# Merging three attention groups one block earlier, with the output scaled as it leaves PSUM, in an eight-core hybrid decoder layer

## The chip, the cores and the metric

The kernel runs on one Trainium2 chip with 8 cores. Every core runs the same program on its own prompt and its own 4 of the 32 sample tokens, and no core waits for another. The metric is the device time of the slowest core in microseconds (us), as the median of several runs.

## The reference, cut to what matters

One layer of a decoder: three groups of dilated sliding-window attention (windows 128, 512, 2048; dilations 1, 4, 16; 8 heads of 64) and an RWKV-7 branch read the same normalised input, then come a projection and a SwiGLU FFN. What the change touches is how the three groups' outputs are merged:

```python
for g, (window, dilation) in enumerate(A_GROUPS):
    q, k, v = (t.reshape(Bn, T, A_HEADS, HEAD_DIM) for t in a_parts[3 * g:3 * g + 3])
    q, k = rope(q, pos), rope(k, pos)
    o, lse = dilated_window_prompt(q, k, v, window, dilation)   # softmax(q k / 8) v, m + log(den)
    outs.append(o)
    lses.append(lse)
alpha = jax.nn.softmax(jnp.stack(lses, axis=0), axis=0)[..., None]
o_a = jnp.sum(alpha * jnp.stack(outs, axis=0), axis=0).reshape(Bn, T, A_WIDTH)
```

## The kernel before, in words

The program has stages that end in a barrier of all engines: norm and transpose of the input, attention, RWKV, projections and FFN. The attention stage handles the 2048 tokens of each group as 16 blocks of 128 queries (NB = 16), 48 blocks in all (NQ): blocks 0 to 15 are the group with dilation 16, blocks 16 to 31 the one with dilation 4, blocks 32 to 47 the one with dilation 1. A block's un-normalised output, its 8 row sums and its 8 row maxima form a row tile of 528 columns. For blocks 0 to 31 the row tile is stored to DRAM (num_scr). For blocks 32 to 47 the rows of the same tokens of both earlier groups are loaded beside the own row (tile t_nr, 128 x 3 x 528), and the three are merged.

The work is a software pipeline written out by hand. Each engine has a function with a loop over an iteration t: B_tensor for TensorE, B_vector for VectorE, B_scalar for ScalarE, B_pool for GpSimd, B_sync for SyncE, whose queue issues the DMAs (B_pool's issues weight loads). Engines work strictly in the order of these loops and meet through counting semaphores. In iteration t:

- TensorE projects q of block t (L477, 8 matmuls), computes the scores of block t - 1 in two halves (L507, L514), transposes the second half of the probabilities of block t - 2 (L527), projects k, transposes the merged rows of block t - 4 (L565), projects v, transposes the first half of the probabilities of t - 1, multiplies probabilities and values of block t - 2 (L540, into the PSUM bank M1_, waits for the k rotation of block t), and transposes q (L551) and k (L554) of block t.
- VectorE rotates q of block t (L736, L737), finishes the merge of block t - 4 (B_merge3_vec: L783, L788), takes the row maxima of t - 1, first half (L751, L753), starts the merge of t - 3 (B_merge1_vec: L759, L763), takes the second half's maxima, rotates k (L736, L737), goes on with the merge of t - 3 (B_merge2_vec: L768, L770, L772, L774, L777), and copies the output of block t - 2 from M1_ into the row tile (L892). In iterations 36 to 39, as in two other stretches, a product and a reduction for the sample tokens follow (L814, L816). Iterations 44 and 45 end with the small operations of the samples' softmax (B_sample1_vec, B_sample2_vec), iteration 49 with B_sample3_vec.
- ScalarE copies transposed probabilities (L649), takes the exponentials of block t - 1 (L640, two halves), between them those of the merge weights of t - 3 (L660) and the copy of the transposed merged rows (L666), copies v (L676), and q and k transposed (L683).
- GpSimd adds the two halves of the rotation of q (L706) and of k (L708; L711 where K is an output), and multiplies the two loaded rows of block t - 3 by their weights (L717, twice).
- SyncE stores rows (L431), output tiles (L407), the merged rows of t - 4 (L445), and loads the rows of block t (L454). The loads of blocks 32 and 33 stand in iteration 33, behind a wait for all row stores, the last of which (block 31) is issued in the same iteration. From block 35 on, the load waits until block t - 3 is merged (signal oq), since there are three row tiles. In iteration 32 GpSimd's queue issues four loads of the next stage's weights (L728, L729). In iteration 40 SyncE issues the loads of the samples' V cache.

In iteration 48 TensorE has 24 matmuls for the samples (L591). Merged rows of block 47 go out in iteration 51, and the stage ends when that store has landed.

```python
                if 2 * NB <= t - 3 < NQ:
                    B_merge2_vec(v, t - 3)
                if 0 <= t - 2 < NQ:
                    v.wait_ge(*BP.to("PV", t - 2))
                    v.tensor_copy(out=nr[(t - 2) % 3][:, 0, 0:512], in_=pb[M1_]).then_inc(*BV.by("O", t - 2))
```

Of the kernel before, what the change touches and what calls it, by code (L numbers as in the profile page):

```python
# [8 lines left out]
ALU = mybir.AluOpType  # L9
# [5 lines left out]
NB = 16  # L15
# [66 lines left out]
def build(tables):  # L82
# [55 lines left out]
    with ExitStack() as st:  # L138
# [175 lines left out]
        NQ = 3 * NB  # L314
# [70 lines left out]
        def h8(ap):  # L385
            return ap.rearrange("p (h e) -> p h e", h=8)
# [264 lines left out]
        def B_scalar(a):  # L651
            for t in range(NQ + 5):
                if 0 <= t - 2 < NQ:
                    B_PT_act(a, t - 2, 1)
                if 0 <= t - 1 < NQ:
                    B_exp_act(a, t - 1, 0)
                b = t - 3
                if 2 * NB <= b < NQ:
                    a.wait_ge(*BV.to("dm", b))
                    a.activation(out=wq[:], in_=dm[:], func=AF.Exp, scale=0.125).then_inc(*BA.by("wq", b))  # L660
                b = t - 4
                if 2 * NB <= b < NQ:
# [34 lines left out]
        def B_pool(p):  # L697
# [3 lines left out]
            for t in range(NQ + 4):  # L701
                if t < NQ:
# [6 lines left out]
                    if kept(t):  # L709
                        p.wait_ge(d_kv[t % 2], 16 * stores_before(t, t % 2))  # L710
                        p.tensor_tensor(out=kv32[t % 2][:, 0, :], in0=t1k[:], in1=t2k[:], op=ALU.add).then_inc(*BG.by("k32", t))  # L711
                b = t - 3
                if 2 * NB <= b < NQ:
                    p.wait_ge(*BV.to("mw", b))
                    for i in range(1, 3):
# [23 lines left out]
        def B_max_vec(v, b, u):  # L739
            c0 = key0(b)  # L740
            row = nr[b % 3]
            v.wait_ge(*BP.to("S", b, u))
            if u == 0 and b >= 3:
                if b - 3 < 2 * NB:
                    v.wait_ge(d_nr[b % 3], 16 * rows_before(b, b % 3))
                else:
                    v.wait_ge(*BV.to("oq", b - 3))
            if u == 0 and b >= 2:
                v.wait_ge(*BA.to("exp", b - 2, 1))
            sc = ps[:, (4 + 2 * u) * 512:(6 + 2 * u) * 512].rearrange("p (e j k) -> p e j k", e=2, j=2)  # L750
            v.tensor_reduce(out=row[:, 0, 520 + 4 * u:524 + 4 * u].rearrange("p (j e) -> p e j", e=2), in_=sc[:, :, :, c0:256], axis=AX.X, op=ALU.max).then_inc(*BV.by("max", b, u))  # L751
            v.wait_ge(*BV.to("max", b, u))
            v.tensor_scalar(out=nm[b % 2][:, 4 * u:4 * u + 4], in0=row[:, 0, 520 + 4 * u:524 + 4 * u], scalar1=-0.125, scalar2=None, op0=ALU.mult).then_inc(*BV.by("nm", b, u))  # L753
# [11 lines left out]
        def B_merge2_vec(v, b):  # L765
# [7 lines left out]
            v.wait_ge(*BV.to("rden", b))  # L773
            v.tensor_tensor(out=wq[:], in0=wq[:], in1=dsum[:].unsqueeze(1).broadcast_to([128, 3, 8]), op=ALU.mult).then_inc(*BV.by("mw", b))  # L774
            v.wait_ge(*BV.to("mw", b))
            x_ = h8(row[:, 0, 0:512])
            v.tensor_tensor(out=x_, in0=x_, in1=wq[:, 0, :].unsqueeze(2).broadcast_to([128, 8, 64]), op=ALU.mult).then_inc(*BV.by("mg0", b))  # L777

        def B_merge3_vec(v, b):
            row = nr[b % 3]  # L780
            v.wait_ge(*BG.to("mg", b, 1))
            v.wait_ge(*BV.to("mg0", b))
            v.tensor_tensor(out=row[:, 0, 0:512], in0=row[:, 0, 0:512], in1=row[:, 1, 0:512], op=ALU.add).then_inc(*BV.by("mg1", b))  # L783
            v.wait_ge(*BG.to("mg", b, 2))
            v.wait_ge(*BV.to("mg1", b))
# [77 lines left out]
        def B_vector(v):  # L863
            v.memset(PsT[:], 0.0).then_inc(*BV.by("PsT0"))
            for t in range(NQ + 5):
                k = t // NB
                if t < NQ:
# [4 lines left out]
                    if t:  # L872
                        v.wait_ge(*BG.to("qb", t - 1))
                    B_rope_vec(v, 128, pb[M0_], tab, t1q[:], t2q[:], "ropeq", t)
                if 2 * NB <= t - 4 < NQ:
                    B_merge3_vec(v, t - 4)
                if 0 <= t - 1 < NQ:
                    B_max_vec(v, t - 1, 0)
                if 2 * NB <= t - 3 < NQ:
                    B_merge1_vec(v, t - 3)  # L880
                if 0 <= t - 1 < NQ:
                    B_max_vec(v, t - 1, 1)
                if t < NQ:
# [1 line left out]
                    if t:  # L885
                        v.wait_ge(*(BG.to("k32", t - 1) if kept(t - 1) else BG.to("kb", t - 1)))
                    B_rope_vec(v, 128, pb[M1_], tab, t1k[:], t2k[:], "ropek", t)
                if 2 * NB <= t - 3 < NQ:
                    B_merge2_vec(v, t - 3)
                if 0 <= t - 2 < NQ:  # L890
                    v.wait_ge(*BP.to("PV", t - 2))
                    v.tensor_copy(out=nr[(t - 2) % 3][:, 0, 0:512], in_=pb[M1_]).then_inc(*BV.by("O", t - 2))  # L892
                if t < NQ and t % NB == 0:
                    B_sample_rope_vec(v, k)
                if t < NQ and 4 <= t % NB < 8:
# [2241 lines left out]
```

## Time and profile before

| what | value |
|---|---|
| median of 3 runs | 2299.3 us (2294.79 to 2306.11) |
| profiled execution, device time | 2296.74 us |
| its span on the slowest core (core 1) | 2295.2 us |
| spans of the 8 cores | 2270.5 to 2295.2 us |
| busy share: TensorE, VectorE, ScalarE, GpSimd | 88%, 55%, 44%, 27% |
| mean granted TensorE clock, core 1 | 0.935 |

The table gives the whole run; all times below are of core 1, counted from the start of its span. The attention stage ends at about 637 us; the blocks with a merge run from about 410 us on. A share of busy time over the whole span says little about this stage, which lasts a tenth of it, so the rows further down are of single stretches.

### The profile page before, as it was taken

The numbers are of one execution on the slowest core, as the hardware profiler recorded it, in microseconds if no ns is written. First come the engines' busy times: TensorE is split into PE (matmuls) and PEld (weight loads), VectorE is DVE, ScalarE is ACT, GpSimd is POOL, SyncE is SP. The second block draws the span as 40 slices with busy tenths as digits, with TensorE's granted clock in tenths as the row PEclk, the third lists the DMA queues.
The fourth block names the chain that finished last, engine by engine and source line by source line (L and its number), as shares of the span: only waits on it lengthen the run. The fifth ranks groups of instructions, "written<-read, shape, count | busy, mean of one in ns | idle before, by whom it ended". The sixth has DMA issues, their size and how long they took to land.

```text
span 2295.2 us, 63713 instructions; the slowest of 8 cores (2270.5 to 2295.2 us)
## 1 busy us (share of the span) xinstructions
PE 2026.3 (88%) x22795; PEld 1153.8 (50%) x22795; DVE 1267.6 (55%) x2112; ACT 999.7 (44%) x2275; POOL 625.6 (27%) x793
## 2 busy tenths in 40 slices
PE   2789999887668999989999996799999999999998
PEld 1455444433234665556666665545444455555443
DVE  3565665787666887777878784443344422222222
ACT  4566676655445666556666653311222311111111
POOL 0344333343332443534344433101001121111000
PEclk9999999988878999989999996689999999999999
DMA  9832612631120001341010007450333365443232
GB/s 234 182 110 97 136 43 63 138 111 48 50 73 25 27 13 32 40 68 31 24 31 16 18 10 128 80 117 19 121 120 65 102 99 61 57 56 42 74 112 81
DMA packets 152175, 169.64 MB, mean 74 GB/s; under 512 B 74524, under 2 KB 120220, under 8 KB 151232
## 3 DMA queue, kind: packets, MB, share of 16 engines
q1 hardware_dynamic: 66848, 122.27, 16.7%
q0 software_dynamic: 85024, 43.29, 15.4%
q8 instruction: 194, 3.18, 0.5%
q14 instruction: 109, 0.89, 0.1%
HBM read 157.95 MB, written 50.88 MB: 91 GB/s over the span
## 4 chain that ended last, share of the span: by engine, by line
PE 71%; DVE 10%; issue 8%; ACT 4%; DMA 4%; POOL 3%; DVEq 0%; SPq 0%; ACTq 0%; POOLq 0%
PE ps L1303 27%; PE ps L2867 13%; PE ps L2745 8%; PE ps L2910 7%; PE ps L477 6%; DVE t_nr L751 3%; PE ps L2730 2%; POOL t_kb L708 2%; DMA t_Axst<-x 1%; ACT t_Pq L640 1%; PE ps L1434 1%; PE ps L507 1%; DMA num_scr<-t_nr 1%; PE ps L2514 1%; DVE t_t2k L737 1%
## 5 line engine op out<-in xcount | busy, mean ns | idle before, releaser
L1303 PE MATMUL ps<-t_hc,t_Wr 128*128 128x512 bf16 (+1 forms) x864 | 211.8, 391 | 24.0 <-DMA t_bo<-bo 15.1
L477 PE MATMUL ps<-t_W,t_hT 128*128 128x512 bf16 x768 | 194.1, 404 | 5.9 <-ACT t_Vr L676 2.1
L2969 DVE TENSOR_TENSOR t_actT<-t_sgl,ps 128x410 bf16<-128x410 f32 (+1 forms) x110 | 64.1, 582 | 233.8 <-PE ps L2867 233.8
L640 ACT ACTIVATE t_Pq<-ps,t_nm 128x256 bf16<-128x256 f32 (+1 forms) x384 | 158.8, 440 | 49.3 <-DVE t_mx L759 23.3
L2867 PE MATMUL ps<-t_hF,t_WG 128*128 128x410 bf16 (+1 forms) x880 | 170.9, 336 | 1.0 <-DMA t_WG<-w_gate 0.9
L2867 PE MATMUL ps<-t_hF,t_WU 128*128 128x410 bf16 (+1 forms) x880 | 170.9, 336 | 0.6 <-DMA t_WU<-w_up 0.6
L2910 PE MATMUL ps<-t_Wd,t_actT 128*128 128x512 bf16 (+1 forms) x748 | 161.8, 379 | 0.0
L2919 ACT ACTIVATE t_sgl<-ps 128x410 f32<-128x410 f32 (+1 forms) x110 | 56.4, 513 | 240.1 <-PE ps L2867 240.1
L649 ACT COPY t_Pk<-ps 128x1024 bf16<-128x1024 bf16 (+1 forms) x96 | 82.4, 858 | 146.3 <-PE ps L527 146.3
L2053 DVE TENSOR_TENSOR t_NW<-ps,t_NW 128x512 bf16<-128x512 f32 x128 | 88.4, 690 | 91.3 <-ACT t_NW L1968 61.9
L1303 PEld LDWEIGHTS ps<-t_hc,t_Wr 128*128 128x128 bf16 (+1 forms) x864 | 79.0, 100 | 117.8 <-issue 39.2
L1303 PE MATMUL ps<-t_NW,t_Lt 64*64 64x128 bf16 (+1 forms) x2560 | 107.8, 228 | 30.2 <-issue 8.5
L477 PEld LDWEIGHTS ps<-t_W,t_hT 128*128 128x128 bf16 x768 | 91.8, 126 | 78.8 <-issue 27.9
L2745 PE MATMUL ps<-t_hc,t_Wg 128*128 128x512 bf16 x512 | 122.3, 394 | 3.5 <-SPq L162 3.5
L2867 PEld LDWEIGHTS ps<-t_hF,t_WU 128*128 128x128 bf16 x880 | 85.2, 97 | 68.7 <-issue 1.0
L2867 PEld LDWEIGHTS ps<-t_hF,t_WG 128*128 128x128 bf16 x880 | 85.0, 97 | 68.2 <-issue 1.3
L2910 PEld LDWEIGHTS ps<-t_Wd,t_actT 128*128 128x128 bf16 (+1 forms) x748 | 72.5, 97 | 89.1 <-issue 0.9
L1303 PEld LDWEIGHTS ps<-t_NW,t_Lt 64*64 64x64 bf16 x2560 | 84.7, 116 | 53.7 <-issue 50.8
L706 POOL TENSOR_TENSOR t_qb<-t_t1q,t_t2q 128x512 bf16<-128x512 f32 x48 | 64.5, 1344 | 166.8 <-DVE t_t2q L737 166.8
L1975 ACT CAST t_Lt<-ps 128x512 bf16<-128x512 f32 x160 | 94.7, 592 | 26.0 <-PE ps L1303 26.0
L708 POOL TENSOR_TENSOR t_kb<-t_t1k,t_t2k 128x512 bf16<-128x512 f32 x48 | 60.8, 1267 | 164.0 <-DVE t_dm L768 73.5
L1968 ACT CAST t_NW<-ps 128x512 bf16<-128x512 f32 x128 | 74.9, 585 | 70.3 <-PE ps L1303 69.6
(401 smaller groups left out, 4332.7 us busy)
## 6 DMA issues: line engine op xcount, KB each, us to landing
t_hc<-hT_scr SPq DMA_DIRECT2D x12, 1024.0 KB, 8.7
kv_p<-t_kv SPq DMA_DIRECT2D x21, 512.0 KB, 2.6
num_scr<-t_nr SPq DMA_DIRECT2D x32, 264.0 KB, 3.0
t_nr<-num_scr SPq DMA_DIRECT2D x16, 528.0 KB, 3.9
t_Axst<-x SPq DMA_DIRECT2D x16, 512.0 KB, 12.2
t_Rx<-x SPq DMA_DIRECT2D x16, 512.0 KB, 4.9
x_scr<-t_Rx SPq DMA_DIRECT2D x16, 512.0 KB, 2.9
t_Yx<-x_scr SPq DMA_DIRECT2D x16, 512.0 KB, 4.1
```

What stands on the lines that cost most here:

```text
L477: ins = pe.matmul(pb[M1_ if j == 1 else M0_], lhsT=hT[:, kc, tok0:tok0 + d * 127 + 1:d], rhs=W3[k % 2][j][:, kc, :], start=(kc == 0), stop ...
L640: ins = a.activation(out=Pq[u][:, hh, c0:256], in_=pb[4 + 2 * u + hh % 2][:, hh // 2 * 256 + c0:hh // 2 * 256 + 256], func=AF.Exp, scale=0 ...
L649: a.copy(out=Pk[u][:, :, k0:2, :], in_=pbh[T0_].rearrange("p (h k q) -> p h k q", h=4, k=2)[:, :, k0:2, :]).then_inc(*BA.by("PT", b, u))
L708: p.tensor_tensor(out=kb[t % 2][:], in0=t1k[:], in1=t2k[:], op=ALU.add).then_inc(*BG.by("kb", t))
L751: v.tensor_reduce(out=row[:, 0, 520 + 4 * u:524 + 4 * u].rearrange("p (j e) -> p e j", e=2), in_=sc[:, :, :, c0:256], axis=AX.X, op=ALU.ma ...
L1303: return pe.matmul(out, lhsT=lhsT, rhs=rhs, start=start, stop=stop, skip_group_check=True)
L1968: a.copy(out=NW[:, :, 0, :], in_=S01[:, :, 0, :]).then_inc(*DA.by("N", p, k))
L1975: a.copy(out=Lt[:].rearrange("p g t -> p (g t)"), in_=S2[:, :]).then_inc(*DA.by("L", p, k))
L2053: return v.tensor_tensor(out=out, in0=in0, in1=in1, op=op)
L2745: ins = pe.matmul(pb[j], lhsT=W[:, kc, c0:c0 + 128], rhs=src[:, kc, :], start=(kc == 0), stop=(kc == nk - 1), skip_group_check=True)
L2867: ins = pe.matmul(pb[2 * (k % 2) + j][:, 0:n_], lhsT=W[f % 2][:, kc, :], rhs=hF[:, kc, hc0:hc0 + n_], start=(kc == 0), stop=(kc == 7), ski ...
L2910: ins = pe.matmul(pb[4 + 2 * (q % 2) + hf][0:nrow(i), :], lhsT=actT[:, f, i * 128:i * 128 + nrow(i)], rhs=Wd[:, f, hf * 512:(hf + 1) * 512 ...
```

## The change

The merge of block b is begun in iteration b + 2 instead of b + 3 on VectorE, ScalarE and GpSimd. The own output of a merged block is no longer copied from PSUM and then scaled in SBUF: one VectorE operation reads it from PSUM, multiplies it by its weight and writes it into the row tile. The two additions of the merge (B_merge3_vec) move from behind the q rotation of iteration b + 4 to the end of iteration b + 3. ScalarE's exponential of the weights now also waits for GpSimd's second product of the block before, and the first maxima of a block wait for the output of the block three before instead of its merge. TensorE's transpose of the merged rows stays in iteration b + 4, and SyncE's function is unchanged.

```diff
--- before.py
+++ after.py
@@ -654,9 +654,11 @@
                     B_PT_act(a, t - 2, 1)
                 if 0 <= t - 1 < NQ:
                     B_exp_act(a, t - 1, 0)
-                b = t - 3
+                b = t - 2
                 if 2 * NB <= b < NQ:
                     a.wait_ge(*BV.to("dm", b))
+                    if b > 2 * NB:
+                        a.wait_ge(*BG.to("mg", b - 1, 2))
                     a.activation(out=wq[:], in_=dm[:], func=AF.Exp, scale=0.125).then_inc(*BA.by("wq", b))
                 b = t - 4
                 if 2 * NB <= b < NQ:
@@ -709,7 +711,7 @@
                     if kept(t):
                         p.wait_ge(d_kv[t % 2], 16 * stores_before(t, t % 2))
                         p.tensor_tensor(out=kv32[t % 2][:, 0, :], in0=t1k[:], in1=t2k[:], op=ALU.add).then_inc(*BG.by("k32", t))
-                b = t - 3
+                b = t - 2
                 if 2 * NB <= b < NQ:
                     p.wait_ge(*BV.to("mw", b))
                     for i in range(1, 3):
@@ -744,7 +746,7 @@
                 if b - 3 < 2 * NB:
                     v.wait_ge(d_nr[b % 3], 16 * rows_before(b, b % 3))
                 else:
-                    v.wait_ge(*BV.to("oq", b - 3))
+                    v.wait_ge(*BV.to("O", b - 3))
             if u == 0 and b >= 2:
                 v.wait_ge(*BA.to("exp", b - 2, 1))
             sc = ps[:, (4 + 2 * u) * 512:(6 + 2 * u) * 512].rearrange("p (e j k) -> p e j k", e=2, j=2)
@@ -773,13 +775,13 @@
             v.wait_ge(*BV.to("rden", b))
             v.tensor_tensor(out=wq[:], in0=wq[:], in1=dsum[:].unsqueeze(1).broadcast_to([128, 3, 8]), op=ALU.mult).then_inc(*BV.by("mw", b))
             v.wait_ge(*BV.to("mw", b))
-            x_ = h8(row[:, 0, 0:512])
-            v.tensor_tensor(out=x_, in0=x_, in1=wq[:, 0, :].unsqueeze(2).broadcast_to([128, 8, 64]), op=ALU.mult).then_inc(*BV.by("mg0", b))
+            v.wait_ge(*BP.to("PV", b))
+            v.tensor_tensor(out=h8(row[:, 0, 0:512]), in0=h8(pb[M1_]), in1=wq[:, 0, :].unsqueeze(2).broadcast_to([128, 8, 64]), op=ALU.mult).then_inc(*BV.by("O", b))
 
         def B_merge3_vec(v, b):
             row = nr[b % 3]
             v.wait_ge(*BG.to("mg", b, 1))
-            v.wait_ge(*BV.to("mg0", b))
+            v.wait_ge(*BV.to("O", b))
             v.tensor_tensor(out=row[:, 0, 0:512], in0=row[:, 0, 0:512], in1=row[:, 1, 0:512], op=ALU.add).then_inc(*BV.by("mg1", b))
             v.wait_ge(*BG.to("mg", b, 2))
             v.wait_ge(*BV.to("mg1", b))
@@ -872,12 +874,10 @@
                     if t:
                         v.wait_ge(*BG.to("qb", t - 1))
                     B_rope_vec(v, 128, pb[M0_], tab, t1q[:], t2q[:], "ropeq", t)
-                if 2 * NB <= t - 4 < NQ:
-                    B_merge3_vec(v, t - 4)
                 if 0 <= t - 1 < NQ:
                     B_max_vec(v, t - 1, 0)
-                if 2 * NB <= t - 3 < NQ:
-                    B_merge1_vec(v, t - 3)
+                if 2 * NB <= t - 2 < NQ:
+                    B_merge1_vec(v, t - 2)
                 if 0 <= t - 1 < NQ:
                     B_max_vec(v, t - 1, 1)
                 if t < NQ:
@@ -885,11 +885,13 @@
                     if t:
                         v.wait_ge(*(BG.to("k32", t - 1) if kept(t - 1) else BG.to("kb", t - 1)))
                     B_rope_vec(v, 128, pb[M1_], tab, t1k[:], t2k[:], "ropek", t)
-                if 2 * NB <= t - 3 < NQ:
-                    B_merge2_vec(v, t - 3)
-                if 0 <= t - 2 < NQ:
+                if 2 * NB <= t - 2 < NQ:
+                    B_merge2_vec(v, t - 2)
+                elif 0 <= t - 2 < NQ:
                     v.wait_ge(*BP.to("PV", t - 2))
                     v.tensor_copy(out=nr[(t - 2) % 3][:, 0, 0:512], in_=pb[M1_]).then_inc(*BV.by("O", t - 2))
+                if 2 * NB <= t - 3 < NQ:
+                    B_merge3_vec(v, t - 3)
                 if t < NQ and t % NB == 0:
                     B_sample_rope_vec(v, k)
                 if t < NQ and 4 <= t % NB < 8:
```

## Rows read from the trace of the kernel before

**Rows 1.** Windows: busy us and count of PE, PEld, DVE, ACT, POOL; then clock, DMA share, GB/s

```profile
439.00:547.00 108.00, 87.02 (x638) 41.66 (x639) 86.90 (x152) 60.79 (x174) 44.70 (x32) 0.87 0.27 84
226.00:383.00 157.00, 144.03 (x1147) 76.43 (x1145) 101.59 (x158) 105.63 (x325) 48.35 (x40) 1.00 0.33 81
```

**Rows 2.** Timeline of one block, 500.9 to 514.5 us: start, duration

```profile
500.87 0.69 DVE L736 TENSOR_TENSOR t_t1q<-ps,t_rope 128x512 f32<-128x512 f32 x1 [2.36 <-PE ps L477]
...
502.08 0.68 DVE L783 TENSOR_TENSOR t_nr<-t_nr 128x512 f32<-128x512 f32 x1
...
502.93 1.51 DVE L788 TENSOR_TENSOR t_oq<-t_nr 128x512 bf16<-128x512 f32 x1 [0.17 <-PE ps L527]
...
504.61 1.22 DVE L751 TENSOR_REDUCE t_nr<-ps 128x4 f32<-128x1024 f32 x1 [0.17 <-PE ps L477]
...
508.01 0.69 DVE L736 TENSOR_TENSOR t_t1k<-ps,t_rope 128x512 f32<-128x512 f32 x1
...
509.44 1.27 POOL L708 TENSOR_TENSOR t_kb<-t_t1k,t_t2k 128x512 bf16<-128x512 f32 x1 [5.56 <-DVE t_dm L768]
...
510.86 0.69 DVE L777 TENSOR_TENSOR t_nr<-t_nr,t_wq 128x512 f32<-128x512 f32 x1
510.90 2.55 POOL L717 TENSOR_TENSOR t_nr<-t_nr,t_wq 128x512 f32<-128x512 f32 x2 [0.18 <-DVE t_wq L774]
...
511.24 3.10 PE L477 MATMUL ps<-t_W,t_hT 128*128 128x512 bf16 x8
...
514.52 0.69 DVE L736 TENSOR_TENSOR t_t1q<-ps,t_rope 128x512 f32<-128x512 f32 x1 [2.37 <-PE ps L477]
```

**Rows 3.** VectorE's and GpSimd's operations on whole rows: min/median/max ns

```profile
L892 DVE COPY t_nr<-ps x48: 677/692/694, 103.0 to 622.8; 128x512 f32<-128x512 f32 x48
...
L777 DVE TENSOR_TENSOR t_nr<-t_nr,t_wq x16: 691/692/1625, 429.7 to 629.0; 128x512 f32<-128x512 f32 x16
...
L717 POOL TENSOR_TENSOR t_nr<-t_nr,t_wq x32: 1034/1487/1554, 429.8 to 630.6; 128x512 f32<-128x512 f32 x32
```

**Rows 4.** Sample products of iterations 36 to 39: busy us, mean ns

```profile
L814 DVE TENSOR_TENSOR t_prods<-t_Kc,t_qbc 128x512 f32<-128x512 f32 x4 | 3.7, 930 | 0.0
...
L816 DVE TENSOR_REDUCE t_SCs<-t_prods 128x8 f32<-128x512 f32 x4 | 2.7, 685 | 0.4
```

**Rows 5.** Timeline around the first merge, 410 to 433 us

```profile
410.13 0.69 DVE L736 TENSOR_TENSOR t_t1q<-ps,t_rope 128x512 f32<-128x512 f32 x1 [2.27 <-PE ps L477]
...
412.65 0.21 DVE L753 TENSOR_SCALAR t_nm<-t_nr 128x4 f32<-128x4 f32 x1
...
415.00 1.27 SPq L454 DMA_DIRECT2D t_nr<-num_scr  x2
...
425.00 0.18 DVE L759 TENSOR_REDUCE t_mx<-t_nr 128x8 f32<-128x24 f32 x1 [2.83 <-DMA t_nr<-num_scr]
...
433.00 0.69 DVE L736 TENSOR_TENSOR t_t1q<-ps,t_rope 128x512 f32<-128x512 f32 x1 [1.97 <-PE ps L477]
```

**Rows 6.** DMA issues to 440 us, then from 440 us: median to landing

```profile
t_nr<-num_scr SPq DMA_DIRECT2D x4, 528.0 KB, 11.0
...
t_nr<-num_scr SPq DMA_DIRECT2D x12, 528.0 KB, 3.7
```

**Rows 7.** Timeline: starts of iterations 44, 46 and 47, and a sample transpose of 45

```profile
541.81 0.69 DVE L736 TENSOR_TENSOR t_t1q<-ps,t_rope 128x512 f32<-128x512 f32 x1 [2.38 <-PE ps L477]
...
570.63 0.34 PE L581 MATMUL ps<-t_ident,t_Ps 32*128 32x32 f32 x3 [2.80 <-DVE t_Ps L838]
...
573.92 0.69 DVE L736 TENSOR_TENSOR t_t1q<-ps,t_rope 128x512 f32<-128x512 f32 x1 [2.53 <-PE ps L477]
...
586.34 0.69 DVE L736 TENSOR_TENSOR t_t1q<-ps,t_rope 128x512 f32<-128x512 f32 x1 [1.15 <-PE ps L477]
```

**Rows 8.** Chain that ended last: the samples' matmuls, and the stage's last store

```profile
607.98 11.07 PE ps L591 x24
...
634.66 2.23 DMA oaT_scr<-t_oaT
```

## The prediction

> **What bounds the kernel now.** All engines stop at the end of the attention stage, so what counts is how early it ends: 34.66 + 2.23 past 600 us, 636.9 [rows 8]. I read the windows first. With a merge VectorE is busy for 86.9 of 108 us, more than in blocks without (101.6 of 157), TensorE for 87.0, and its granted clock averages 0.87 instead of 1.00 [rows 1]: no engine is full, so a loop through several engines sets the pace. The timeline of one block shows it [rows 2]. From q rotation to q rotation it takes 514.52 - 500.87 = 13.65 us:
>
> - VectorE, rotation of q to first maxima, the two additions of the old merge between them: 3.74
> - first maxima to rotation of k: 3.40
> - rotation of k, two operations, to the start of GpSimd's addition of k: 1.43
> - GpSimd's addition, then to the next q projection: 1.80
> - projection at the lower clock (3.10 of it) and the hand-over to VectorE: 3.28
>
> VectorE waits only 2.37 us in it, for that projection. So whatever stands on VectorE between the projection of q and the rotation of k costs its full time. What follows the rotation of k fits into the return path through GpSimd and TensorE.
>
> The timeline around the first merge shows a second bound [rows 5]. VectorE waits 2.83 us for loaded rows, until 425.00. They were issued only at 415.00, as the last row store had to land first, and took some 10 us; the four row loads issued before 440 us have a median of 11.0 us, the twelve after it 3.7 [rows 6]. The bulk loads of weights are in flight until then.
>
> **The change part by part.**
>
> *Additions moved to the end of the block.* The stretch from rotation to maxima loses 504.61 - 502.08 = 2.53 us [rows 2], the two additions with the two waits of 0.17 beside them. The loop becomes 13.65 - 2.53 = 11.1 us, or 9.9 if the projection runs at the upper clock (about 1.2 less).
>
> Those waits: an operation that needs the one just before starts 0.17 us after its end (L788), while L783 starts less than that after the rotation's. The Trainium skill's VectorE: DVE Perf Modes, section The DRAIN you can't avoid, says that a semaphore between VectorE operations costs nothing extra. By that rule the 0.17 of the maxima (1.7 us in ten blocks) would not come back; the row shows it as idle time, and I count it.
>
> *Copy and product become one.* A PSUM copy and an SBUF product of 0.69 us each become one operation; starts lie 0.60 apart, so VectorE saves 0.6 per block. The new operation's price isn't in the trace: below, the copy's 0.68 [rows 3]; above, the old product's longest, 1.63, when GpSimd was at work. The rotation has the same shape and sources, PSUM and a broadcast SBUF operand, and takes 0.69 [rows 2]: I take that. The 48 copies from PSUM never exceeded 0.694, though GpSimd was multiplying beside at least some, so reading PSUM is no burden there [rows 3].
>
> The Trainium skill's GPSIMD Engine Reference, section Key points, says that GpSimd contends with VectorE instructions that have two SBUF inputs. By it the new operation is never held. Held every time it would add 0.9 us a block.
>
> *VectorE's own load.* At the block's end its order is now weights, product, two additions. Counting from the rotation of q: maxima at 1.2, rotation of k at 4.6, new product at 7.5 (510.86 - 508.01 further on), first addition at 8.1. GpSimd multiplies at the same time, 1.03 us each undisturbed, 2.55 for the pair here [rows 2, 3]. Additions of two SBUF rows can be held: L788 took 1.51 beside GpSimd's q addition, against 0.69 alone. With one or both held, the last ends between 10.2 and 11.2; the next rotation can start at about 10.9. Both loops (11.1 cold, 9.9 warm; VectorE 10.5 to 11.2) then lie close together, and I take **10.9 us** a block, 2.75 less. At the upper clock TensorE needs 9.4 (144.0 us busy in 157 without a merge, some 9 a block, plus four transposes), ScalarE 60.8/108 x 13.65 = 7.7: neither binds.
>
> *Iterations 36 to 39* add a product and a reduction for the samples on VectorE [rows 4]. So far they hid in its wait; with VectorE the bound they show. A mean of 0.93 contains waiting for GpSimd, so 0.69 + 0.69 less overlap: 1.2 a block, **12.1**.
>
> *First merge one block earlier.* Its wait for the rows moves from iteration 35 to 34, and the rows don't come earlier: SyncE's order is the same, and the store of block 31 still precedes the load. VectorE reaches the merge at 412.65 [rows 5] and stands until 425.00: 12.4 us instead of 2.8. From there iteration 34 goes on as 35 did, so the q rotation of iteration **35** starts at 433.0, where that of 36 did. A whole block is lost at first; it comes back one block late or not at all.
>
> *Other waits.* ScalarE's weights wait for GpSimd's second product of the block before, which ends some 8 us sooner: nothing. Behind it stand the merged rows' copy and the second half of the exponentials. The product waits for the values' matmuls, which follow the rotation of k (5.9) and end by about 7: nothing, or 0.2. The row load of block t on SyncE now waits for a merge that ends at 10.8 of iteration t, and its rows are needed at 2.7 of iteration t + 2: 13.7 us for a landing of 3.7 [rows 6]. The merge used to allow some 29. GpSimd's queue has no DMA behind the moved products after iteration 32. TensorE's transpose of merged rows finds them ready.
>
> *Iterations 44 and 45.* They took 573.92 - 541.81 = 32.1 us [rows 7]. In 44 TensorE waits for ScalarE, which now comes earlier: 13.1. In 45 the next projection stands behind a transpose of VectorE's sample weights (570.63), and those are now behind the two additions: 15.9, only half a microsecond less. Sum 29.0.
>
> *The end.* From the rotation of 47 to the samples' matmuls it took 607.98 - 586.34 = 21.6 us [rows 7, 8]; no additions ahead of the last maxima: 17.8. From the matmuls' end (619.05) to the last landing it took 17.8. One merge fewer hangs behind: block 47's product comes right after its values, then additions 1.5, sample operations 1.9, additions 1.5, transpose, copy and store about 3.6: 12.0.
>
> **The sum**, from 433.0: iteration 35 10.9, 36 to 39 48.4, 40 to 43 43.6 gives 535.9 for the start of 44 (before: 541.8); 44 and 45 29.0, 46 10.9 gives 575.8 (before: 586.3); plus 17.8, 11.1 and 12.0 gives **616.7**, against 636.9. That is **20.2 us** off: 5.9 up to iteration 44 (ten shorter blocks would give more, but the first wait takes one whole block back), 3.1 in 44 and 45, 1.5 in 46, 3.8 to the samples' matmuls, 5.8 behind them. Nothing behind the barrier changes. Against the profiled execution (2296.7 device, 2295.2 span) 2276.5; the median of the runs lies 2.6 higher: **2279**. A measurement of this kernel can tell about 0.5%, 11.5 us, from no change.
>
> **Rivals.**
>
> *A: the pace falls only to 12.* The new product is held by GpSimd too (+0.9) and the clock stays low, so ten blocks cost 1.1 more each: 20.2 - 11 = 9 off, **2290**. For it: the longest product of 1.63. Against: copies from PSUM that were never held [rows 3]. 0.11.
>
> *B: slower, by late row loads.* A wait for loaded rows takes the additions' place in every block from the twelve loads after 440 us. It decides once landings exceed 13.7 us, and would have to reach 16.3 each to cost 31 us, the gain and 11.5 more. At 17, twelve times 3.3 is 40: **2319**. For it: 11.0 as a median ahead of 440 us. Against: 3.7 after [rows 6]. 0.03.
>
> *C: the first wait is mostly avoided*, were the row store and load to land sooner: 10 more off, **2269**. Against: in iteration 33 nothing of their order is changed. 0.04.
>
> *D: shorter blocks also keep TensorE's clock up* (9.9 a block by that loop) and GpSimd never holds the additions (VectorE below 10), 1.0 less in the six blocks without sample work: 6 more off, **2273**. For it: a clock of 1.00 in the stretch where blocks came at 9.8 [rows 1]. Against: L788 held for 0.8 us in rows 2. 0.10.
>
> **How the numbers follow.** Forecast 0.72 (2274 to 2286), A 0.11, B 0.03, C 0.04, D 0.10. The range takes in 10.5 to 11.6 a block (4 less, 7 more), iterations 44 and 45 unchanged (3 more), and A: 2268 to 2291. Faster by over 0.5%: forecast, C, D, 0.86 less 0.01 for the edge: 0.85. Within 0.5%: A and that edge, 0.12. Slower: B, 0.03.
>
> **What the profile after would show.** L777 reads PSUM at 0.69 us, L892 only 32 times. The wait for loaded rows stands once, 12 us long, in iteration 34, and the rotation of 35 starts at 433. Blocks 40 to 43 lie 10.9 apart, 36 to 39 12.1, with VectorE not waiting for the q projection; an L783 or L788 of 1.4 sits beside L717. The granted clock of the merge blocks rises from 0.87. The stage ends near 617. I am wrong if blocks stay above 12, if more merges wait for DMA, or if a later stage gives the time back.

## The result, and the profile after

| | before | after |
|---|---|---|
| median of 6 runs | 2300.2 us | 2277.5 us |
| ratio, 95% interval | | 0.9905 (0.9885 to 0.9924) |
| profiled execution, device time | 2296.7 us | 2269.2 us |
| slowest core, span | core 1, 2295.2 us | core 5, 2267.7 us |
| rotation of q of iteration 33 to the last store's landing | 235.5 us | 214.3 us |

The change takes 22.7 us off by the medians and 21.8 by the ratio; 2279 was forecast for the median. Some executions of every kernel here have cores of one half of the chip slowed by several per cent; the medians count them, the ratios leave them out, and where they were many (the third and fourth experiment) the profiled execution's time is given and not the median.

The last line of the table measures the stage from one fixed event, since the start of iteration 33 itself differs by up to 6 us between cores. It is about a tenth of the span; the whole attention stage, whose first output is copied at 103.0 [rows 3], is nearer a quarter. The line shortens by 21.2 us, about what the medians and the ratio give. On all eight cores it is 231.7 to 236.2 us before (median 236.1) and 211.3 to 214.6 after (median 214.2).

No later stage gives anything back: from the landing to the end of the span it takes 1634.8 to 1658.3 us before, by core, and 1642.5 to 1652.2 after. On the two slowest cores these are 1658.3 and 1652.2, so the profiled executions differ by 27.5 us, 6.1 more than the stage. Cores of one execution differ by more than that there, and no part of the change accounts for it.

Two windows of core 5 after the change, of the four blocks with sample products and the four after them; the columns are those of [rows 1]:

```profile
443.50:490.80 47.30, 41.21 (x320) 19.86 (x318) 42.42 (x77) 30.69 (x88) 20.18 (x16) 0.93 0.24 69
490.80:532.50 41.70, 38.23 (x322) 19.14 (x320) 37.16 (x69) 30.49 (x88) 20.09 (x16) 1.00 0.50 143
```

VectorE is now busy 37.2 of 41.7 us, what is missing being gaps of 0.1 to 0.5 us, mostly behind its own results, and the granted clock is back at 1.00 in blocks 40 to 43 and at 0.93 in the four with sample products; before, the same blocks had 0.88 and 0.87.

One block of the timeline, which answers to [rows 2]:

```profile
501.26 0.68 DVE L738 TENSOR_TENSOR t_t1q<-ps,t_rope 128x512 f32<-128x512 f32 x1
...
502.46 1.21 DVE L753 TENSOR_REDUCE t_nr<-ps 128x4 f32<-128x1024 f32 x1
...
505.84 0.69 DVE L738 TENSOR_TENSOR t_t1k<-ps,t_rope 128x512 f32<-128x512 f32 x1
...
507.27 1.27 POOL L710 TENSOR_TENSOR t_kb<-t_t1k,t_t2k 128x512 bf16<-128x512 f32 x1 [3.33 <-DVE t_dm L770]
...
508.73 2.49 POOL L719 TENSOR_TENSOR t_nr<-t_nr,t_wq 128x512 f32<-128x512 f32 x2 [0.18 <-DVE t_wq L776]
508.75 0.69 DVE L779 TENSOR_TENSOR t_nr<-ps,t_wq 128x512 f32<-128x512 f32 x1 [0.17 <-DVE t_wq L776]
...
509.25 1.89 PE L477 MATMUL ps<-t_W,t_hT 128*128 128x512 bf16 x8 [0.18 <-ACT t_Vr L678]
509.36 0.95 DVE L785 TENSOR_TENSOR t_nr<-t_nr 128x512 f32<-128x512 f32 x1
...
510.49 1.27 DVE L790 TENSOR_TENSOR t_oq<-t_nr 128x512 bf16<-128x512 f32 x1 [0.17 <-DVE t_nr L785]
...
511.69 0.68 DVE L738 TENSOR_TENSOR t_t1q<-ps,t_rope 128x512 f32<-128x512 f32 x1
```

From q rotation to q rotation it is 10.43 us. The maxima follow the rotation after 1.20 us, with no addition between. The q rotation has no idle time in front of it any more: the projection of TensorE begins at 509.25 and takes 1.89 us instead of 3.10, so it is there before VectorE is. Both additions now stand beside GpSimd's two products, and they are held: they take 0.95 and 1.27 us instead of 0.68. The second starts at 510.49 and ends at 511.76, 0.54 us behind the end of GpSimd's second product at 511.22. The first starts at 509.36, while a product runs that began at 508.73. The trace gives the two products as one piece; if the first took its shortest time of 1.03 us [rows 3], it ended at 509.76, by estimate, and the addition 0.55 us behind it.

The first merge, which answers to [rows 5]:

```profile
409.89 0.69 DVE L738 TENSOR_TENSOR t_t1q<-ps,t_rope 128x512 f32<-128x512 f32 x1 [2.27 <-PE ps L477]
...
412.42 0.20 DVE L755 TENSOR_SCALAR t_nm<-t_nr 128x4 f32<-128x4 f32 x1
425.14 0.18 DVE L761 TENSOR_REDUCE t_mx<-t_nr 128x8 f32<-128x24 f32 x1 [12.53 <-DMA t_nr<-num_scr]
...
433.06 0.69 DVE L738 TENSOR_TENSOR t_t1q<-ps,t_rope 128x512 f32<-128x512 f32 x1 [2.42 <-PE ps L477]
```

VectorE is ready at 412.6 and idle for 12.53 us, until the rows of block 32 have landed; the rotation of iteration 35 starts at 433.06. Forecast were 12.4 us and 433.0. This is the slowest core: iteration 34 takes 19.6 to 23.2 us on the eight cores, against 9.3 before.

The fused product and the second addition, by line (minimum, median, maximum in ns), beside [rows 3]:

```profile
L779 DVE TENSOR_TENSOR t_nr<-ps,t_wq x16: 690/691/693, 429.9 to 605.1; 128x512 f32<-128x512 f32 x16
```

```profile
L790 DVE TENSOR_TENSOR t_oq<-t_nr x16: 691/1276/1346, 442.2 to 611.0; 128x512 bf16<-128x512 f32 x16
```

The fused product, with one PSUM and one SBUF input, took 690 to 693 ns in all 16 cases, though GpSimd multiplied beside it. The addition, with two SBUF inputs, is held in most.

The end of the chain, which answers to [rows 8]:

```profile
590.82 11.10 PE ps L591 x24
...
604.73 0.19 DVE t_wq L776
...
606.82 0.06 DVE t_oq L790
...
608.79 1.01 DVE t_uo L855
...
610.95 0.70 DVE t_oq L790
...
612.63 0.59 ACT t_oaT L668
613.29 2.21 DMA oaT_scr<-t_oaT
```

From the samples' matmuls' end (601.92) to the last landing (615.50) it is 13.6 us instead of 17.8.

### The profile page after: what moved, and what is told of

Its sections match the earlier page's. It is cut to its first block, busy times and chain, and to the rows that moved or that the text cites. A ratio compares the mean times of both kernels' runs of the same rounds, so it can differ in the third digit from the quotient of the medians.

```text
span 2267.7 us, 63712 instructions; the slowest of 8 cores (2248.5 to 2267.7 us)
## 1 busy us (share of the span) xinstructions
PE 2010.6 (89%) x22795; PEld 1152.8 (51%) x22795; DVE 1252.9 (55%) x2096; ACT 999.5 (44%) x2275; POOL 618.9 (27%) x793
## 4 chain that ended last, share of the span: by engine, by line
PE 68%; DVE 11%; issue 8%; ACT 4%; DMA 4%; POOL 3%; DVEq 0%; SPq 0%; ACTq 0%; POOLq 0%
PE ps L1305 26%; PE ps L2869 13%; PE ps L2747 8%; PE ps L2912 7%; PE ps L477 4%; DVE t_nr L753 3%; PE ps L2732 2%; POOL t_kb L710 2%; DMA t_Axst<-x 1%; ACT t_Pq L640 1%; PE ps L1436 1%; PE ps L2516 1%; DMA num_scr<-t_nr 1%; DVE t_t2k L739 1%; DVE t_t1k L738 1%
## 5 line engine op out<-in xcount | busy, mean ns | idle before, releaser
L477 PE MATMUL ps<-t_W,t_hT 128*128 128x512 bf16 x768 | 186.7, 392 | 7.2 <-ACT t_Vr L678 3.1
L649 ACT COPY t_Pk<-ps 128x1024 bf16<-128x1024 bf16 (+1 forms) x96 | 82.5, 859 | 139.5 <-PE ps L527 139.5
## 6 DMA issues: line engine op xcount, KB each, us to landing
t_Axst<-x SPq DMA_DIRECT2D x16, 512.0 KB, 12.5
```

Source lines behind the costliest of these rows:

```text
L477: ins = pe.matmul(pb[M1_ if j == 1 else M0_], lhsT=hT[:, kc, tok0:tok0 + d * 127 + 1:d], rhs=W3[k % 2][j][:, kc, :], start=(kc == 0), stop ...
L649: a.copy(out=Pk[u][:, :, k0:2, :], in_=pbh[T0_].rearrange("p (h k q) -> p h k q", h=4, k=2)[:, :, k0:2, :]).then_inc(*BA.by("PT", b, u))
```

## The experiments

The starts of the q rotations give the length of each iteration. This table was worked out from the timelines of the slowest core of each kernel's profile, in us; the last column runs from the rotation of iteration 33 to the last store's landing:

```
kernel                      34     35    36-39   40-43        44     45     46    47 to end   from 33
before (core 1)             9.3   13.6   13.6    13.6         15.7   16.5   12.4   50.6        235.5
after (core 5)             23.2   10.4   11.8    10.43        12.2   15.9   10.6   44.3        214.3
e1_adds_last (5)            9.3   13.5   12.3    10.9 (13.6)  12.8   16.4   11.0   51.9        219.7
e2_adds_first (2)          23.4   13.3   13.6    13.7         15.4   16.6   12.2   44.1        242.7
e3_two_ops (6)             24.4   11.3   12.7    11.3 (11.9)  13.4   16.8   11.7   45.0        228.1
e4_rows_early (5)           9.7   10.4   11.8    10.43        12.2   15.9   10.6   44.3        200.9
e5_before_rows_early (7)    9.3    9.9   13.8    13.7         15.7   16.5   12.4   50.6        232.9
e6_loads_late (4)          23.4   10.4   13.6    12.0         13.4   15.9   10.5   46.5        231.2
e8_rows_early_pool_add (5)  9.7   10.1   11.2    10.3         11.6   16.5   10.1   44.0        196.7
```

A figure in brackets is the longest block where one or two stood out of the four; the blocks of e6 are unequal, 11.8 to 16.0 in 36 to 39 and 10.7 to 13.1 in 40 to 43, and its means are rough.

**e1_adds_last: the additions' place alone.** The kernel before, with the additions last in an iteration; the merge isn't begun earlier and copy and product stay apart.

```diff
@@ B_vector
-                if 2 * NB <= t - 4 < NQ:
-                    B_merge3_vec(v, t - 4)
                 if 0 <= t - 1 < NQ:
                     B_max_vec(v, t - 1, 0)
...
                 if 0 <= t - 2 < NQ:
                     v.wait_ge(*BP.to("PV", t - 2))
                     v.tensor_copy(out=nr[(t - 2) % 3][:, 0, 0:512], in_=pb[M1_]).then_inc(*BV.by("O", t - 2))
+                if 2 * NB <= t - 4 < NQ:
+                    B_merge3_vec(v, t - 4)
@@ B_merge_pe
-            t = b + 4
+            t = b + 5
```

ScalarE's copy and SyncE's store of the merged rows follow one iteration later too, and as in the change the maxima wait for the output of three blocks before and the weights for GpSimd's second product.

> The kernel before with one part of the change only: the two additions of a merge stand at the end of an iteration, the merge is not begun earlier, copy and product stay two operations (the transpose and the store of merged rows come an iteration later). If the place of the additions sets the pace, blocks 40 to 43 fall from 13.65 to about 11.0 us, 36 to 39 to 12.4, the wait for loaded rows stays 2 to 3 us in iteration 35, and the whole comes to about 2277 us. If instead starting the merge earlier or fusing the copy is what shortened the blocks, they stay above 12.5 and the time near 2295.

Measured: 2277.6 us, ratio 0.992 (0.989 to 0.995). Blocks 40 and 41 take 10.9 us, 36 to 39 12.3. VectorE's second addition and q rotation in the timeline of core 5:

```profile
491.11 1.28 DVE L790 TENSOR_TENSOR t_oq<-t_nr 128x512 bf16<-128x512 f32 x1 [0.17 <-PE ps L477]
492.31 0.68 DVE L738 TENSOR_TENSOR t_t1q<-ps,t_rope 128x512 f32<-128x512 f32 x1
...
502.39 0.92 DVE L790 TENSOR_TENSOR t_oq<-t_nr 128x512 bf16<-128x512 f32 x1 [0.53 <-PE ps L477]
503.24 0.68 DVE L738 TENSOR_TENSOR t_t1q<-ps,t_rope 128x512 f32<-128x512 f32 x1
...
516.87 0.69 DVE L738 TENSOR_TENSOR t_t1q<-ps,t_rope 128x512 f32<-128x512 f32 x1 [2.62 <-PE ps L477]
```

The rotation at 503.24 has no wait in front of it, as in the changed kernel. By the whole program's time, moving the additions alone can't be told from the whole change. By the stage it gives most of it: from iteration 33 on it takes 213.2 to 219.8 us on the eight cores, 216.3 in the median, so 19.8 of the 21.9 us that the change takes off by the cores' medians. It keeps the short wait for rows (iteration 35 at 13.5) but has half a microsecond more in a block and a longer end, 51.9 instead of 44.3 us.

Block 42 took 13.6 us on this core and 13.1 on another, with VectorE waiting 2.62 us for the projection (at 516.87). Two more lines of that block show where this began:

```profile
510.19 0.58 ACT L668 COPY t_oaT<-ps 128x512 bf16<-128x512 bf16 x1 [2.06 <-DMA oaT_scr<-t_oaT]
...
513.23 3.46 PE L477 MATMUL ps<-t_W,t_hT 128*128 128x512 bf16 x8 [1.70 <-ACT t_Vr L678]
```

ScalarE couldn't overwrite the tile of merged rows, because its store, issued at 499.02 behind the samples' V cache loads, took 11.1 us to land. So ScalarE's copy of v came late, the projection waited 1.70 us for it, and then took 3.46 us instead of 1.89, at a granted clock of 0.88 in this block against 1.00 in the two before.

**e2_adds_first: the additions' place undone.** The changed kernel, with the additions back ahead of the first maxima.

```diff
@@ B_vector, against the changed kernel
                     B_rope_vec(v, 128, pb[M0_], tab, t1q[:], t2q[:], "ropeq", t)
+                if 2 * NB <= t - 3 < NQ:
+                    B_merge3_vec(v, t - 3)
...
-                if 2 * NB <= t - 3 < NQ:
-                    B_merge3_vec(v, t - 3)
                 if t < NQ and t % NB == 0:
```

> The changed kernel with the two additions put back between the rotation of q and the first maxima, still of a merge begun one block earlier and with the fused product. If their place sets the pace, blocks 36 to 43 take 12.9 to 13.7 us again, VectorE waits for the projection of q again, and since the 12 us wait for rows stays, the time is 2298 to 2303 us, no better than before the change. If the fused product is what counts, blocks stay below 11 and the time near 2279.

Measured: 2303.3 us, ratio to the kernel before 1.001 (0.998 to 1.004). The timeline of VectorE:

```profile
500.14 0.68 DVE L785 TENSOR_TENSOR t_nr<-t_nr 128x512 f32<-128x512 f32 x1
500.99 1.50 DVE L790 TENSOR_TENSOR t_oq<-t_nr 128x512 bf16<-128x512 f32 x1 [0.17 <-PE ps L527]
502.42 1.21 DVE L753 TENSOR_REDUCE t_nr<-ps 128x4 f32<-128x1024 f32 x1
...
512.69 0.69 DVE L738 TENSOR_TENSOR t_t1q<-ps,t_rope 128x512 f32<-128x512 f32 x1 [3.29 <-PE ps L477]
```

Blocks 40 to 43 are back at 13.5 to 13.8 us, and VectorE waits 2.95 to 3.29 us in each for the projection of q (3.29 in the line above): it does less work than before the change, and only waits longer. So the fused product and the earlier start of the merge don't shorten a block while the additions lie on the loop. What the earlier start gives at the end (44.1 instead of 50.6 us) it loses in the first wait (23.4 instead of 9.3 in iteration 34): from iteration 33 on it takes 242.7 us, 7.2 more than before the change. The whole program's time can't tell these 7 us from no change, as its interval reaches from 5 us less to 9 more.

**e3_two_ops: the fusion undone.**

```diff
@@ B_merge2_vec, against the changed kernel
-            v.tensor_tensor(out=h8(row[:, 0, 0:512]), in0=h8(pb[M1_]), in1=wq[:, 0, :].unsqueeze(2).broadcast_to([128, 8, 64]), op=ALU.mult).then_inc(*BV.by("O", b))
+            v.tensor_copy(out=row[:, 0, 0:512], in_=pb[M1_]).then_inc(*BV.by("O", b))
+            v.wait_ge(*BV.to("O", b))
+            v.tensor_tensor(out=h8(row[:, 0, 0:512]), in0=h8(row[:, 0, 0:512]), in1=wq[:, 0, :].unsqueeze(2).broadcast_to([128, 8, 64]), op=ALU.mult).then_inc(*BV.by("mg0", b))
```

> The changed kernel with the output first copied from PSUM and then scaled in SBUF, by two VectorE operations. If VectorE alone bounds the blocks after the change, each of the blocks 40 to 43 takes 0.6 to 0.8 us more than the 10.43 of the changed kernel (11.1), and the time grows by 8 to 10 us to about 2286. If the loop through GpSimd and TensorE or ScalarE bounds them, the second operation hides: 10.4 to 10.6 a block and 2278 to 2280.

Measured: 2287.1 us in the profiled execution, a single one (changed kernel 2269.2 in its own). From iteration 33 on it takes 228.1 us, 13.8 more than the changed kernel, and 11.6 more by the cores' medians; 8 to 10 were expected. The timeline of VectorE:

```profile
507.10 0.69 DVE L738 TENSOR_TENSOR t_t1q<-ps,t_rope 128x512 f32<-128x512 f32 x1 [0.50 <-PE ps L477]
...
515.05 0.69 DVE L779 COPY t_nr<-ps 128x512 f32<-128x512 f32 x1 [0.17 <-DVE t_wq L776]
515.85 0.77 DVE L781 TENSOR_TENSOR t_nr<-t_nr,t_wq 128x512 f32<-128x512 f32 x1
516.53 1.53 DVE L787 TENSOR_TENSOR t_nr<-t_nr 128x512 f32<-128x512 f32 x1
```

and the second addition, by line:

```profile
L792 DVE TENSOR_TENSOR t_oq<-t_nr x16: 691/693/1277, 444.0 to 623.7; 128x512 bf16<-128x512 f32 x16
```

Blocks 42 and 43 take 11.29 us, 0.86 more than with one operation, with no wait for the projection of q and a clock of 1.00: VectorE bounds them. The wait of 0.50 in the first line stands once on this core, between block 40 (granted clock 0.79) and block 41 (0.92); no other block from 36 to 43 has one. With the additions out of the way, the fusion does count, and by more than the 0.6 us between two starts: the product must wait for the copy's result and starts 0.80 us behind it, and it reads two SBUF rows again and is held a little itself (0.77). The two additions only share their time otherwise: 1.53 and 0.69 us here, 0.95 and 1.27 in the changed kernel, 2.2 us in both. Between e1_adds_last, which has the same operations in another order, and the changed kernel the difference is 0.5.

**e4_rows_early: the first wait removed.** Blocks 32 to 35 merge the first 512 tokens. Their rows were stored by blocks 0 to 28; blocks 29 to 31 hold later tokens. So the loads of 32 and 33 needn't wait for the last three stores.

```diff
@@ B_sync, against the changed kernel
+                if t == 2 * NB - 1:
+                    for i in range(3):
+                        s.wait_ge(d_nr[i], 16 * rows_before(2 * NB - 3, i))
+                    for b in (2 * NB, 2 * NB + 1):
+                        tok = blk(b)[2]
+                        s.dma_start(out=nr[b % 3][:, 1:3, :], in_=num_d[:, tok:tok + 128, :].rearrange("g t c -> t g c")).then_inc(d_nin[b % 3], 16)
...
-                for b in ((2 * NB, t) if t == 2 * NB + 1 else (t,) if 2 * NB + 1 < t < NQ else ()):
+                for b in ((t,) if 2 * NB + 1 < t < NQ else ()):
```

> The changed kernel with the loaded rows of blocks 32 and 33 issued in iteration 31, behind the row stores of blocks 0 to 28 alone, which are all that those tokens need. If the 12 us wait in iteration 34 is the price of beginning the merge earlier, it is gone, the rotation of q follows 34 to 35 after 11 us instead of 21 to 23, and the time falls by 10 to 12 us to about 2266. If the wait only moves (to block 34's rows, which still wait for all stores, or to the weights' transfers), the fall is below 4 us: 2274 or more.

Measured: 2270.3 us in the profiled execution and 2261.2 in the fastest; ratio to the kernel before 0.985 (0.978 to 0.993), from these two. The two loads by line, and VectorE at the first merge and the one after it:

```profile
L431 SPq DMA_DIRECT2D t_nr<-num_scr x2: 380/514/648, 381.0 to 381.5; - x2
...
DMA to landing us min/median/max: 5.2/5.6/6.0
```

```profile
417.19 0.69 DVE L744 TENSOR_TENSOR t_t1q<-ps,t_rope 128x512 f32<-128x512 f32 x1 [1.53 <-PE ps L483]
...
419.83 0.17 DVE L767 TENSOR_REDUCE t_mx<-t_nr 128x8 f32<-128x24 f32 x1
```

The loads are issued at 381, 8 us ahead of the weights' loads (389.3), and land in 5.2 and 6.0 us; in the changed kernel they took 9.1 and 11.9. No DMA is waited for: iteration 34 takes 9.7 us, not 23.2, and every later one what it took after the change. From iteration 33 on 13.4 us are gone, somewhat more than the wait of 12.5. The wait didn't move to block 34's rows, whose load still stands behind all stores. The whole program's time shows less of this: the profiled execution isn't shorter than the changed kernel's (2269.2), since on its slowest core the stages behind took 1669.1 us instead of 1652.2. The gain is read from the stage, where all eight cores have it (200.6 to 201.5 us from iteration 33), and e8_rows_early_pool_add, which contains this edit, has it in the whole.

**e5_before_rows_early: the same loads in the kernel before.** The same edit, on the kernel before.

> The kernel before with the same early loads of the rows of blocks 32 and 33. If the first merge's wait is charged by where the merge stands, the kernel before has only its 2.8 us to win: iteration 35 falls from 11.0 to 13.9 us (by core) to about 11, all else stays, and the time is 2294 to 2297. If early loads help by something else (less traffic beside the weights), it gains over 8 us as the changed kernel did: 2290 or less.

Measured: ratio 1.000 (0.996 to 1.004), 2299.9 against 2303.6 us. VectorE in iteration 35:

```profile
419.24 0.69 DVE L742 TENSOR_TENSOR t_t1q<-ps,t_rope 128x512 f32<-128x512 f32 x1 [2.56 <-PE ps L483]
...
421.88 0.17 DVE L765 TENSOR_REDUCE t_mx<-t_nr 128x8 f32<-128x24 f32 x1
...
429.14 0.69 DVE L742 TENSOR_TENSOR t_t1q<-ps,t_rope 128x512 f32<-128x512 f32 x1 [1.24 <-PE ps L483]
```

Iteration 35 falls to 9.9 us, lower than the 11 expected, and 3 us are gone from the stage (232.9 from iteration 33 against 235.5 to 236.2 on most cores); the whole can't be told from no change. The same edit is worth 3 us there and 13 in the changed kernel: what an early load is worth is set by where the merge stands.

**e6_loads_late: how much slack the row loads have.** The load of block b, from block 35 on, is issued in iteration b + 1.

```diff
@@ B_sync, against the changed kernel
-                for b in ((2 * NB, t) if t == 2 * NB + 1 else (t,) if 2 * NB + 1 < t < NQ else ()):
+                for b in ((2 * NB, t) if t == 2 * NB + 1 else (t,) if t == 2 * NB + 2 else (t - 1,) if 2 * NB + 3 < t <= NQ else ()):
                     if b >= 2 * NB + 3:
-                        s.wait_ge(*BV.to("oq", b - 3))
+                        s.wait_ge(*BV.to("oq", b - 2))
```

> The changed kernel with the row loads of blocks 35 to 47 issued one iteration later. The forecast counts 13.7 us from issue to use and a landing in 3.7; one iteration of 10.4 to 11.8 less leaves 2 to 3 us, so VectorE waits 1 to 2.5 us for a DMA in each of these merges and the time is 2290 to 2305. If landings are shorter than that or hidden, it stays at 2277 to 2281; if the loads were already close to late in the changed kernel, it is over 2310.

Measured: ratio to the kernel before 0.999 (0.995 to 1.002). Who waited for the loads of rows, in total and times:

```profile
  DVE t_mx L761: 33.1, 11
```

Eleven waits instead of one. The longest, 12.1, is the first merge's; the other ten share 21 us, up to 4.0 each. Of the thirteen merges with a later load three wait for nothing, where a wait in each was expected. From iteration 33 on it takes 231.2 us, 17 more than the changed kernel. One iteration later is already too late, and the changed kernel, which never waits after the first merge, has between nothing and one iteration to spare, as the 13.7 us of lead had it. This is the prediction's rival B, built: late row loads take back the whole gain.

**e8_rows_early_pool_add: what bounds the blocks now.** The early loads, and GpSimd adds the two loaded rows after scaling them, so VectorE has one addition.

```diff
@@ B_pool, behind the two products
+                    p.wait_ge(*BG.to("mg", b, 2))
+                    p.tensor_tensor(out=nr[b % 3][:, 2, 0:512], in0=nr[b % 3][:, 1, 0:512], in1=nr[b % 3][:, 2, 0:512], op=ALU.add).then_inc(*BG.by("ma", b))
@@ B_merge3_vec
-            v.wait_ge(*BG.to("mg", b, 1))
             v.wait_ge(*BV.to("O", b))
-            v.tensor_tensor(out=row[:, 0, 0:512], in0=row[:, 0, 0:512], in1=row[:, 1, 0:512], op=ALU.add).then_inc(*BV.by("mg1", b))
-            v.wait_ge(*BG.to("mg", b, 2))
-            v.wait_ge(*BV.to("mg1", b))
+            v.wait_ge(*BG.to("ma", b))
```

> The changed kernel with early loads, and GpSimd instead of VectorE adds the two scaled loaded rows, so that VectorE has one addition of whole rows per block. If VectorE bounds the blocks at 10.43 us, blocks 40 to 43 fall to 9.8 to 10.1, where the loop over GpSimd, TensorE and ScalarE takes over, blocks 36 to 39 fall from 11.8 to about 10.8, and the stage ends 7 us sooner than with the early loads alone: about 2257. If GpSimd's third operation delays its addition of q in the next iteration, or holds VectorE's remaining one as long as before, blocks stay at 10.4 or rise, and the time is that of the early loads alone, about 2264, or more.

Measured: 2253.9 us, ratio to the kernel before 0.980 (0.977 to 0.983): the fastest version here. From iteration 33 on it takes 196.7 us, 4.3 less than with the early loads alone; 7 were expected. A window and a block's end of core 5:

```profile
470.00:511.00 41.00, 36.82 (x316) 18.71 (x315) 33.89 (x66) 29.53 (x88) 24.53 (x20) 1.00 0.52 146
```

```profile
489.45 0.95 DVE L795 TENSOR_TENSOR t_oq<-t_nr 128x512 bf16<-128x512 f32 x1
...
489.57 1.89 PE L483 MATMUL ps<-t_W,t_hT 128*128 128x512 bf16 x8 [0.42 <-ACT t_Vr L684]
...
491.44 1.27 POOL L727 TENSOR_TENSOR t_nr<-t_nr 128x512 f32<-128x512 f32 x1
...
491.64 0.69 DVE L746 TENSOR_TENSOR t_t1q<-ps,t_rope 128x512 f32<-128x512 f32 x1 [1.23 <-PE ps L483]
```

VectorE is busy for 33.9 us of 41 and waits 1.23 us for the projection of q again: it no longer bounds. But blocks only fall from 10.43 to 10.30. The projection itself begins 0.42 us late, behind ScalarE's copy of v ([0.42 <-ACT t_Vr L684]). As far as this timeline shows, the loop now closes over ScalarE and TensorE, at 10.3 and not at the 9.8 to 10.1 expected; no run changed ScalarE's part to test it. Blocks with sample products gain 0.6. So VectorE did bound, and the next bound was 0.1 us behind it in the plain blocks.

## Why the prediction was right, and where its terms were off

**Which loop bounds, and what lies on it.** It said that the additions cost their full time because they stand between the projection of q and the rotation of k. e2_adds_first shows it by putting them back (10.43 to 13.7), e1_adds_last by moving them and what follows them alone (13.65 to 10.9). Their stretch accounts for 2.53 us of the 3.22 that a block lost. With it the granted clock went from 0.88 to 1.00, and the projection from 3.10 to 1.89 us. It went back to 0.88 in e2_adds_first, so it goes with the additions' place; no run changed the clock by itself, so what each of the two is worth alone isn't shown.

**The pace.** 10.9 was forecast, 12.1 with sample products, for nine iterations 102.9 us; core 5 took 99.5: 10.44, four of 11.8, four of 10.43. The two loops were said to be close, VectorE's own at 10.5 to 11.2, and it came out just below that. The step that was mis-sized is how long GpSimd holds VectorE. I placed the end of the last addition between 10.2 and 11.2 us after the rotation and took 10.9; it ends at 10.5, since each addition waits only for the end of the product that is running. The other loop is no longer close, as the clock came back: of its two lengths, 11.1 with the projection at 3.10 us and 9.9 at 1.89, the second holds in the plain blocks. That the clock would rise was forecast, how far was not.

**The fused product.** 0.69 us taken, 0.69 measured in 16 of 16, so it was never held. The Trainium skill's GPSIMD Engine Reference (Key points) names VectorE instructions with two SBUF inputs, besides those in a 2-port mode, as the ones that contend with GpSimd. The trace agrees, and e3_two_ops shows the other side: the product of two SBUF inputs takes 0.77 us in the median of 16.

**The waits between VectorE's own operations.** Idle time of 0.17 us stands in front of each operation that needs the one just before (L790 behind L785, 14 of 16 times, 2.4 us in all), while L785, which doesn't need L779, starts 0.61 us after it. The Trainium skill's VectorE: DVE Perf Modes (The DRAIN you can't avoid) has a semaphore behind each of eight copies in a row cost nothing extra. For operations that need each other's result these rows show otherwise, and the row was the better guide.

**The first wait.** 12.4 us forecast, 12.53 measured, and on this core a block lost as computed. The 12.4 counts from the start of the last operation before the wait (412.65 for 0.21 us); from its end it is 12.1. e4_rows_early and e5_before_rows_early show that the wait is charged by where the merge stands.

**44 and 45.** 29.0 forecast, 28.1 measured: 45 exact at 15.9, since the samples' weights stand behind the additions, 44 at 12.2.

**The end.** It was forecast too short, 40.9 us from the rotation of 47 to the last landing, and took 44.3. Of that 1.8 lie ahead of the samples' matmuls (19.6 instead of 17.8) and 1.6 behind them (13.6 instead of 12.0). Ahead of them I took off 3.8 us for additions that no longer stand before the last maxima, and 2.1 came off. All of the 2.1 is gained by the last block's scores. Their first line before:

```profile
599.12 1.01 PE L507 MATMUL ps<-t_amask,t_identb 128*128 128x512 bf16 x2 [1.85 <-ACT t_QK L683]
```

and after:

```profile
581.90 1.01 PE L507 MATMUL ps<-t_amask,t_identb 128*128 128x512 bf16 x2 [2.67 <-ACT t_QK L685]
```

From the rotation of 47 to these scores it is 12.8 us before and 10.7 after; from the scores to the samples' matmuls 8.9 in both. The second pair of additions, which is gone too, moved the last maxima forward but nothing behind them: the exponentials stand behind ScalarE's copy of the transposed probabilities (L649), which starts 3.9 us after these scores in both. Behind the matmuls, the pieces that the prediction lists add up to 8.5 of its 12.0 us, and 3.5 are left for the way to the additions (3.8 measured). The additions of block 46 took 2.3 us instead of 1.5, held by GpSimd's products of 47, the sample operations 2.1 instead of 1.9, the last additions 1.8 instead of 1.5.

**The total.** From the rotation of 35, the prediction has 4.6 us too many up to that of 47, and 3.4 too few from there. They nearly cancel: 616.7 forecast for the end of the stage, 615.5 measured. That the total is so near is luck in these two terms. So it is in part for the whole: against the profiled execution 2276.5 was forecast and 2269.2 measured, where 6.1 of the 7.3 lie behind the stage, while the median of the runs, 2277.5, is 8.3 above that execution and not 2.6.

**The rivals.** The pace of 12 (A) didn't come, as the product was never held and the clock rose. Late loads (B) didn't: they land in 4.1 us in the median. e6_loads_late shows that they decide one iteration later. C, the avoided first wait, didn't happen by itself, and was then built. Of D one half came, a clock of 1.00 in the plain blocks; its other half, additions that are never held, didn't.

## What to carry to other kernels

Where no engine is full, write down the loop through the engines and ask of every operation on the busiest one whether it stands on that loop or behind its last hand-over; moving two additions past the hand-over gave some 20 of the 22 us, and with them back in their place neither one operation less nor an earlier start shortened a block. Starting a consumer one block earlier moves its first wait too: look at what the first load stands behind, as here a wait for all stores where 29 of 32 were enough, and it is worth more after the change than before. When the busiest engine is relieved, measure what comes next, since it may be as little as 0.1 us behind, as here.

## What the runs showed of the hardware that was not expected

A VectorE addition of two SBUF rows that meets a running GpSimd operation ends some 0.55 us after that operation ends (511.76 after 511.22). Two such additions alternate with two GpSimd products, and in these blocks neither waited for more than one of them: 952 and 1276 ns in the median instead of 680. Loads of rows of 528 KB took 9 to 16 us while GpSimd's weight loads were under way (9.9, 12.1 and 15.7 before, 9.1, 11.9 and 14.7 after), and 5.2 and 6.0 when issued 8 us ahead of them. A store of 128 KB behind the V cache loads took 11.1 us in e1_adds_last, where such stores have a median of 2.2 in the changed kernel (one took 11.2 there, and nothing waited for it), and by way of ScalarE's wait for it one block was 2.7 us longer than those before.
